# LayerNorm sums of a convolution layer as two half-width products in one PSUM bank

**Profiler page.** One profiled execution on the slowest core, in us unless ns is written; L12 is line 12 of the kernel. 1 busy time (PEld: TensorE's weight loads), 2 busy tenths in 40 slices (PEclk: granted clock), 3 DMA queues, 4 the chain that ended last, 5 costly groups with the idle time before them and its releaser, 6 DMA issues.

```text
span 1633.3 us, 29558 instructions; the slowest of 8 cores (1624.9 to 1633.3 us)
## 1 busy us (share of the span) xinstructions
PE 1508.3 (92%) x9624; PEld 833.6 (51%) x9624; DVE 952.7 (58%) x1838; ACT 855.0 (52%) x1769; POOL 171.2 (10%) x287
## 2 busy tenths in 40 slices
PE   1699997999999999999878999899999999999995
PEld 0366665544544545545435666645454455454552
DVE  1444434992646675765864344379545667666686
ACT  2723335774555737456472233467554674554844
POOL 4012210110000000001301121111000000010000
PEclk9799998999999999999999999999999999999998
DMA  9778886654045562627734898645602726164243
GB/s 208 124 130 156 147 149 109 101 81 103 1 104 143 110 149 33 156 71 161 138 58 82 142 169 156 118 84 98 129 1 47 199 46 156 59 142 117 75 94 129
DMA packets 131523, 182.68 MB, mean 112 GB/s; under 512 B 11952, under 2 KB 59056, under 8 KB 131120
## 3 DMA queue, kind: packets, MB, share of 16 engines
q0 software_dynamic: 59968, 94.91, 37.3%
q1 hardware_dynamic: 71408, 85.89, 17.6%
HBM read 206.18 MB, written 47.19 MB: 155 GB/s over the span
## 4 chain that ended last, share of the span: by engine, by line
PE 72%; DVE 10%; DMA 6%; issue 5%; ACT 4%; SPq 1%; DVEq 0%; ACTq 0%; POOL 0%; POOLq 0%
PE ps L434 15%; PE ps L523 12%; PE ps L502 8%; PE ps L514 7%; PE ps L599 5%; PE ps L446 5%; PE ps L574 3%; DVE TFS L1126 3%; DMA XT<-xT 3%; PE ps L435 2%; DVE AR L1070 2%; PE ps L600 2%; PE ps L524 2%; PE ps L560 2%; PE ps L559 2%
## 5 line engine op out<-in xcount | busy, mean ns | idle before, releaser
L523 PE MATMUL ps<-WB,HT 128*128 128x512 bf16 x1120 | 267.8, 379 | 11.2 <-DVE AR L1172 7.3
L434 PE MATMUL ps<-HT,WA 128*128 128x512 bf16 (+1 forms) x1260 | 260.6, 349 | 14.3 <-ACT HT L703 8.4
L1075 DVE SCALAR_TENSOR_TENSOR XT<-ps,MOD,XT 128x512 f32<-128x512 f32 (+1 forms) x240 | 151.2, 658 | 104.6 <-PE ps L504 56.5
L434 PEld LDWEIGHTS ps<-HT,WA 128*128 128x128 bf16 x1260 | 122.5, 99 | 122.1 <-issue 22.2
L523 PEld LDWEIGHTS ps<-WB,HT 128*128 128x128 bf16 x1120 | 108.2, 98 | 143.0 <-issue 16.4
L1030 DVE TENSOR_TENSOR WB<-ps,FST 128x512 bf16<-128x512 f32 (+1 forms) x96 | 57.7, 602 | 202.7 <-ACT FST L719 199.3
L719 ACT ACTIVATE FST<-ps 128x512 f32<-128x512 f32 (+1 forms) x96 | 50.3, 525 | 223.8 <-PE ps L435 217.9
L502 PE MATMUL ps<-AR 128*128 128x512 bf16 (+1 forms) x720 | 137.6, 343 | 1.9 <-DVE TFS L1128 1.9
L490 PE MATMUL ps<-HT,WA 128*128 128x512 bf16 (+1 forms) x672 | 136.3, 343 | 3.2 <-ACT TB L790 2.1
L514 PE MATMUL ps<-HT,WA 128*128 128x512 bf16 (+1 forms) x672 | 135.5, 343 | 2.0 <-DVE AR L1172 2.0
L681 ACT ACTIVATE TB<-XT 128x512 bf16<-128x512 f32 (+1 forms) x120 | 63.8, 555 | 107.0 <-DVE XT L1075 77.5
(11 more groups left out here) (194 smaller groups left out, 2580.6 us busy)
## 6 DMA issues: line engine op xcount, KB each, us to landing
st<-FST SPq DMA_DIRECT2D x160, 256.0 KB, 2.6
WA<-cwin POOLq DMA_DIRECT2D x92, 256.0 KB, 5.5
WB<-rwvg POOLq DMA_DIRECT2D x16, 1024.0 KB, 11.5
AR<-WB SPq DMA_DIRECT2D x128, 90.0 KB, 6.4
ADA<-adaw POOLq DMA_DIRECT2D x32, 256.0 KB, 7.1
FST<-adaw POOLq DMA_DIRECT2D x32, 256.0 KB, 7.2
AR<-cwout POOLq DMA_DIRECT2D x16, 512.0 KB, 6.4
WA<-rwqk POOLq DMA_DIRECT2D x32, 256.0 KB, 6.4
```

The lines of the kernel that those rows point to most:

```text
L434: e.matmul(pa[:, :n], lhsT=w[:, kt, :], rhs=HT[:, kt, t0:t0 + n], start=(kt == 0), stop=False)
L523: e.matmul(pv[:], lhsT=HT[:, kt, t * 128:(t + 1) * 128], rhs=wv[:, kt, :], start=(kt == 0), stop=False)
L1075: e.scalar_tensor_tensor(out=XT[:, ft, t0:t0 + n], in0=pbank(key)[:, :n], scalar=MODS[l][:, 16 + ft, cond_of(bi):cond_of(bi) + 1], in1=XT[ ...
```

**Timings so far.**

- median of 3 runs: 1638.37 us (1638.26 to 1638.9)
- profiled execution, slowest core (core 1): 1633.3 us span
- TensorE, VectorE, ScalarE busy: 92%, 58%, 52%
- L482 and L484, 512 columns, each of 64: 379 ns from start to end
- L1044 square on VectorE, 512 and 256 columns: 424 and 292 ns
- L738 square on ScalarE, 512 and 256 columns: 628 and 416 ns
- L784 Exp, 512 and 256 columns: 630 and 418 ns
- last gate work of VectorE (L1128), then L502, layer 0: begin at 357.26 and 358.05 us
- layer 2: last 12 pairs, statistics, gate stage begin: 1068.4, 1072.90, 1082.87 us

**Computes.**

```python
def layer_norm(x, g, b):
    xf = x.astype(jnp.float32)
    mu = jnp.mean(xf, axis=-1, keepdims=True)
    var = jnp.mean(jnp.square(xf - mu), axis=-1, keepdims=True)
    y = (xf - mu) * lax.rsqrt(var + EPS) * g.astype(jnp.float32) + b.astype(jnp.float32)
    return y.astype(x.dtype)

def conv_mixer(h, w_in, dw, dw_b, ln_g, ln_b, w_out):
    a, b, g = jnp.split(h @ w_in, 3, axis=-1)
    u = a * jax.nn.sigmoid(b)
    u = lax.conv_general_dilated(u, dw[:, None, :], ...) + dw_b   # depthwise, width 31
    u = jax.nn.silu(layer_norm(u, ln_g, ln_b))                    # over 2048 channels
    return (u * jax.nn.silu(g)) @ w_out
```

**Modification.** The two products of a pair write 64 partitions each of one bank: the sums of outputs to partitions 0 to 63, those of squares to 64 to 127, each with 64 columns of `ONESI`. The statistics are then computed on partitions 64 to 127. One more copy brings the mean to partitions 0 to 63, and one more Exp brings the reciprocal deviation there. ScalarE makes 20 of the 48 squares and VectorE 28. One bank per block is claimed in place of two.

```diff
--- before.py
+++ after.py
@@ -356,11 +356,12 @@
 
         PAIR0 = [(ct, bi) for bi in BI for ct in range(2)]
         SUMS = [(bi, ct) for cts in (range(12), range(12, 16)) for bi in BI for ct in cts]
+        ACT_SQUARES = [i for i in range(48) if i % 5 in (0, 2)]
         AB = PAIR0 + [(ct, bi) for ct in range(2, 16) for bi in BI]
 
         def sq_done(l, i):
 
-            return (dve_done if i % 2 else act_done), ("csq", l) + SUMS[i]
+            return (act_done if i in ACT_SQUARES else dve_done), ("csq", l) + SUMS[i]
 
         def ab_weights(l, ct, w):
 
@@ -472,16 +473,15 @@
                         conv_dw(l, 2 * pr + k)
                         mod_drain(mods_after(pr, 2 + k))
                 for bi in BI:
-                    claim(("mean", l, bi), ring=CONV)
                     claim(("c2", l, bi), ring=CONV)
                 for i, (bi, ct) in enumerate(SUMS):
                     n = BLKS[bi][1]
-                    p1, p2 = ps[banks.where[("mean", l, bi)]], ps[banks.where[("c2", l, bi)]]
+                    p1, p2 = ps[banks.where[("c2", l, bi)]][0:64], ps[banks.where[("c2", l, bi)]][64:128]
                     for k in range(2):
                         q.wait_ge(c_in[k], ("c", l, (4 if ct < 12 else 6) + k))
-                    e.matmul(by_phase(p1, bi), lhsT=ONESI[:], rhs=conv_out(ct, bi), start=(ct == 0), stop=(ct == 15)).then_inc(*pe_done.mark(("meanmm", l, bi, ct)))
+                    e.matmul(by_phase(p1, bi), lhsT=ONESI[:, 0:64], rhs=conv_out(ct, bi), start=(ct == 0), stop=(ct == 15)).then_inc(*pe_done.mark(("meanmm", l, bi, ct)))
                     q.wait_ge(*sq_done(l, i))
-                    e.matmul(p2[:, :n], lhsT=ONESI[:], rhs=TB[i % 4][:, :n], start=(ct == 0), stop=(ct == 15)).then_inc(*pe_done.mark(("csqmm", l, i)))
+                    e.matmul(p2[:, :n], lhsT=ONESI[:, 64:128], rhs=TB[i % 4][:, :n], start=(ct == 0), stop=(ct == 15)).then_inc(*pe_done.mark(("csqmm", l, i)))
                 for ct, bi in GATES:
                     t0, n = BLKS[bi]
                     pg = claim(("g", l, ct, bi), ring=CONV)
@@ -774,14 +774,15 @@
                                 conv_sigmoid(l, ct, bi)
                     for ct in (2 * pr, 2 * pr + 1):
                         conv_evict(l, j, ct)
-                for i in range(0, 48, 2):
+                for i in ACT_SQUARES:
                     conv_square(l, i)
                 for bi, (t0, n) in enumerate(BLKS):
                     q.wait_ge(dve_done, ("cvar", l, bi))
                     m2 = TF[2 * (bi % 2) + 1]
-                    e.activation(out=m2[:, :n], in_=m2[:, :n], func=AF.Ln).then_inc(*act_done.mark(("cln", l, bi)))
+                    e.activation(out=m2[64:128, :n], in_=m2[64:128, :n], func=AF.Ln).then_inc(*act_done.mark(("cln", l, bi)))
                     q.wait_ge(act_done, ("cln", l, bi))
-                    e.activation(out=RS[:, BLKS[bi][0]:BLKS[bi][0] + n], in_=m2[:, :n], func=AF.Exp, scale=-0.5).then_inc(*act_done.mark(("crs", l, bi)))
+                    e.activation(out=RS[64:128, t0:t0 + n], in_=m2[64:128, :n], func=AF.Exp, scale=-0.5)
+                    e.activation(out=RS[0:64, t0:t0 + n], in_=m2[64:128, :n], func=AF.Exp, scale=-0.5).then_inc(*act_done.mark(("crs", l, bi)))
                 for i, (ct, bi) in enumerate(GATES):
                     t0, n = BLKS[bi]
                     q.wait_ge(pe_done, ("g", l, ct, bi))
@@ -1049,18 +1050,21 @@
                 q.wait_ge(pe_done, ("meanmm", l, bi, 15))
                 if bi == 2:
                     q.wait_ge(dve_done, ("nmr", l, 0))
-                e.tensor_copy(out=mu[:, :n], in_=pbank(("mean", l, bi))[:, :n]).then_inc(*dve_done.mark(("free", ("mean", l, bi))))
-                q.wait_ge(dve_done, ("free", ("mean", l, bi)))
-                e.tensor_tensor(out=m2[:, :n], in0=mu[:, :n], in1=mu[:, :n], op=ALU.mult).then_inc(*dve_done.mark(("mu2", l, bi)))
+                q.wait_ge(pe_done, ("csqmm", l, SUMS.index((bi, 15))))
+                e.tensor_copy(out=mu[64:128, :n], in_=pbank(("c2", l, bi))[0:64, :n]).then_inc(*dve_done.mark(("mu", l, bi)))
+                q.wait_ge(dve_done, ("mu", l, bi))
+                e.tensor_tensor(out=m2[64:128, :n], in0=mu[64:128, :n], in1=mu[64:128, :n], op=ALU.mult).then_inc(*dve_done.mark(("mu2", l, bi)))
                 q.wait_ge(pe_done, ("csqmm", l, SUMS.index((bi, 15))))
                 q.wait_ge(dve_done, ("mu2", l, bi))
-                e.tensor_tensor(out=m2[:, :n], in0=pbank(("c2", l, bi))[:, :n], in1=m2[:, :n], op=ALU.subtract).then_inc(*dve_done.mark(("free", ("c2", l, bi))))
-                q.wait_ge(dve_done, ("free", ("c2", l, bi)))
-                e.tensor_scalar(out=m2[:, :n], in0=m2[:, :n], scalar1=0.0, scalar2=EPS, op0=ALU.max, op1=ALU.add).then_inc(*dve_done.mark(("cvar", l, bi)))
+                e.tensor_tensor(out=m2[64:128, :n], in0=pbank(("c2", l, bi))[64:128, :n], in1=m2[64:128, :n], op=ALU.subtract).then_inc(*dve_done.mark(("cdif", l, bi)))
+                q.wait_ge(dve_done, ("cdif", l, bi))
+                e.tensor_scalar(out=m2[64:128, :n], in0=m2[64:128, :n], scalar1=0.0, scalar2=EPS, op0=ALU.max, op1=ALU.add).then_inc(*dve_done.mark(("cvar", l, bi)))
+                e.tensor_copy(out=mu[0:64, :n], in_=pbank(("c2", l, bi))[0:64, :n]).then_inc(*dve_done.mark(("free", ("c2", l, bi))))
 
             def conv_shift(l, bi):
                 t0, n = BLKS[bi]
                 q.wait_ge(act_done, ("crs", l, bi))
+                q.wait_ge(dve_done, ("free", ("c2", l, bi)))
                 e.scalar_tensor_tensor(out=NMR[:, t0:t0 + n], in0=TF[2 * (bi % 2)][:, :n], scalar=-1.0, in1=RS[:, t0:t0 + n], op0=ALU.mult, op1=ALU.mult).then_inc(*dve_done.mark(("nmr", l, bi)))
 
             def conv_z(l, ct, bi):
@@ -1110,8 +1114,9 @@
                             conv_band(l, 2 * pr + 2 + k, g)
                         mod_drain(mods_after(pr, 2 + k))
                 mod_drain(2)
-                for i in range(1, 48, 2):
-                    conv_square(l, i)
+                for i in range(48):
+                    if i not in ACT_SQUARES:
+                        conv_square(l, i)
                 conv_var(l, 0)
                 conv_var(l, 1)
                 conv_shift(l, 0)
```

**Forecast.** Only the last 12 pairs (4.5 us) and VectorE's statistics (9.98 us) were taken to lie on the path. Two layers at 2.2 us made 4.4 us slower, tempered to 4: 1642.4 us, range 1638.8 to 1645.5.

**Outcome.** About level: a run takes 0.27% more time than it did.

The changed kernel takes 1641.55 us where the kernel before takes 1638.08 us in the same rounds: ratio 1.0027, 95% interval 1.0017 to 1.0037. It is 3.5 us slower. The prediction was 1642.4 us, in a range of 1638.8 to 1645.5.

What follows compares the result with a forecast made beforehand.

Steps and rivals of the forecast that it cites:

- three more copies and an Exp on the path: VectorE's statistics, both convolution layers: copies of 0.79, 0.79 and 0.53 us and a second Exp add about 2.2 us per layer.
- The halves overlap: TensorE's pairs: half-width products run side by side and halve the pairs' time; an assumption, at about 3 in 4.
- The gain of the first 36 pairs goes into a wait: TensorE, both layers: the first 36 pairs, limited by squares, end some 3.5 us before the data of the last 12.
- the last 12 pairs begin with their data whenever the first 36 are done: TensorE: the last 12 pairs start at 279.27 us with their transfer, so savings in the first 36 go into the wait.
- The clock takes the gain of the last 12 pairs: TensorE after the wait: the granted clock falls to about half, cancelling the 1.5 us per layer saved by overlap.
- their old 4.5 us at half clock: Last 12 pairs on TensorE: overlapped but at half clock they take 4.5 us, leaving nothing to pay for the 2.2 us.
- the 3 us that the prediction named for that case: Last 12 pairs with overlapping halves and no clock loss: squares limit them to about 3 us, 1.5 us less per layer.
- the case that was to end at 1639.8 us: Strongest way not to be slower: halves overlap and clock stays up, 2 x 0.7 = 1.4 us more; no separate chance given.

**Why the prediction was right.**

**The main cause** is VectorE's longer statistics. With them alone, and full-width products, the kernel took 1640.42 us against 1636.18, a ratio of 1.0029 (1.0017 to 1.0040), where the whole change gave 1.0027 (1.0017 to 1.0037). With the half-width products, one bank per block and the new split of the squares alone the ratio was 1.0003 (0.9994 to 1.0011). Per convolution layer the statistics grew from 9.98 us to 12.02 in layer 0 and 12.37 in layer 2. The prediction had said about 2.2 us per layer: three more copies and an Exp on the path. That step held in its sum. Its terms as listed (copies of 0.79, 0.79 and 0.53 us, an Exp of 0.42) add up to 2.5 us, though; in the trace of layer 0 the first two copies cost 0.82 and 0.75 us, while the third runs on VectorE beside ScalarE's Ln and Exp, and it and the second Exp cost about 0.5 us together.

**The halves overlap.** The prediction took this as an assumption, at 3 in 4. The trace shows the two products starting together. This is what the Trainium skill says in "TensorE: Matmul & The Clock Gate", "Part 3: Packing small matmuls": products on different tiles of the array run concurrently. The trace agrees: the two starts are mostly 0.00 to 0.05 us apart. With the outputs landed early the statistics began 4.6 us sooner per layer than in the kernel before with the same early outputs (13.8 against 18.40 us after the last depthwise product). The squares were also split anew between the engines, and no run separates the two.

**The gain of the first 36 pairs goes into a wait.** The prediction gave 3.5 us of idle time; measured were 2.8 to 5.8 us, on average 4.25 in layer 0 and 3.05 in layer 2. One part of this step was read too widely. It took from a single core that the last 12 pairs begin with their data whenever the first 36 are done. In the kernel before TensorE waited for the landing in 6 of the 16 pairs of core and layer. In the other 10 it went on without a wait: in 8 of them the statistics began at 18.40 to 18.44 us after the last depthwise product, as they did with early outputs, and in the other two at 18.6 and 18.9. There the change did move something. It was small, since all else has to wait for the landing: the statistics began 0.18 us later on average in layer 0 and 0.64 us earlier in layer 2. Holding back the weight transfers that share the DMA engines with the outputs shows the size of the limit: with the outputs landed at 4.9 us, no wait was left, and the change made the kernel 4.7 us faster (1634.97 to 1630.23 us).

**The clock takes the gain of the last 12 pairs.** The prediction said that they would take their old 4.5 us at half clock. After waits of 2.8 to 5.8 us the mean granted clock over them was 0.50 to 0.68, and they took 3.8 to 4.2 us up to the statistics. The old 4.5 us were those of cores that wait for their data; over all cores the old mean was 4.26 and 4.23 us, and the new one 4.14 and 4.11. So 0.12 us per layer was left of this gain, where the prediction's sum had nothing. With 14 more products put into the wait the clock stayed at 1.00, on all but one of the cores that still waited, and the pairs took 3.17 us, near the 3 us that the prediction named for that case. The length of the wait alone does not tell whether the clock falls: in the kernel before it stayed at 1.00 after waits of 2.2 and 2.3 us, and in the kernel with the longer statistics alone one core had a mean of 0.73 after 1.60 us.

**The sum.** Two layers of 2.2 us, tempered to 4 us without a term for the 0.4, were forecast; by the traces the statistics cost 4.44 us and the rest gave 0.46 back, 3.96 us in all, and the device time grew by 3.5 us, from 1638.08 to 1641.55. The mechanism was right in the main; that 4 us and 3.96 agree so closely is luck, since the 0.46 is a mean over cores whose landings differ, 0.18 us lost in layer 0 and 0.64 gained in layer 2. The chances were 0.57 for slower by over 0.2% and 0.38 for within 0.2%, and the measured 0.27% lies close to that bound. In the case that was to end at 1639.8 us, 1.4 us slower, the clock stays up; it did so only with work put into the wait, and that kernel took 1639.05 us in rounds whose kernel before took 1636.18, 2.9 us slower (1.7 by the traces).

**What stays open.** The statistics took 0.35 us more in layer 2 than in layer 0 of the changed kernel, as a longer pause (0.52 in place of 0.17 us) ahead of the last block's first copy. With the longer statistics alone they took 11.98 us in both layers, and the gate stage behind them was 0.35 us longer in layer 2; no run tells why. How much of the 4.6 us comes from the width of the products and how much from the new split of the squares is open too. The outputs landed 0.8 us later in layer 0 of the changed kernel's profile than before; in the other profiles with shared transfers the mean was 14.0 to 14.6 us, so it may be no more than how the transfers of that execution fell.

**What to carry to other kernels.**

Before halving one engine's work, find what the next stage waits for on every core, not on the slowest one: here TensorE waited at most 2.3 us for a landing in the kernel before, and that landing kept nearly all of 4.6 us per layer from showing. Spreading a result that all partitions used to receive for free costs whole instructions on the path, since a copy on 64 partitions takes as long as on 128. And a faster stretch that ends in a wait can hand part of its gain to the clock: here the last 12 pairs took 3.8 to 4.2 us behind the wait and 3.17 with the clock up. Transfers that aren't needed soon can be held back behind the ones that are, which was worth 2.4 us to the kernel before and turned the change from 3.5 us slower into 4.7 us faster.

**What was new of the hardware.**

Holding back 1.57 MB of weight transfers brought the landing of 0.66 MB of outputs from 13.9 and 13.3 us to 4.9 us after the last depthwise product, and made even the kernel before 0.15% faster (0.9985). Outputs and weights had shared the engines to the end: in the kernel before the last packets of both fell within 0.1 us of each other on 7 of the 8 cores in layer 0.

VectorE's and ScalarE's times did not depend on whether 64 or 128 partitions were used (0.68 us for a copy of 512 columns, 0.63 us for an Exp). "VectorE: DVE Perf Modes" of the Trainium skill, under "Why `tensor_reduce` can't reduce along partition axis", calls each partition's lane an independent pipeline; the trace agrees in so far as VectorE's copy took 0.68 us over 64 lanes and over 128. Two lines of the changed kernel's groups by line and shape, core 3, 262 to 300 us (count | busy us, mean ns of one | idle before):

```profile
L1054 DVE COPY TFS<-ps 64x512 f32<-64x512 f32 x2 | 1.4, 684 | 0.1
L784 ACT ACTIVATE ARF<-TFS 64x512 f32<-64x512 f32 x2 | 1.3, 627 | 0.2
```

The loading of 64 columns of weights was not shorter than that of 128: 106 ns against 98 in the median, at the full clock.
